# Normalisation, transposes and copies of the output projection moved to other steps of the interleaving plan

## What was changed

The front of a group with n tiles has 2n+1 "out" steps of weight 7, where it had 2n+2 of weight 6. On the odd step of a tile VectorE now adds the residual, waits for ScalarE's square and square root, and normalises the tile in the same step. On the next even step TensorE transposes the tile, ahead of the next tile's first matmuls, and ScalarE copies the transposed tile out. "out" is taken from the list of steps that VectorE and ScalarE hold back until after the next pair. The order on the DMA queue of SyncE follows. The function that decides which pairs sum both rows on VectorE is unchanged, and still counts an "out" step as long.

```diff
@@ front_steps
-    steps += [(("out", g, p), 6.0) for p in range(2 * n + 2)]
+    steps += [(("out", g, p), 7.0) for p in range(2 * n + 1)]
@@ trail (the walk of VectorE and ScalarE)
-                if step[0] in ("in_unit", "gate", "out", "q", "sco") and expert and expert[0] == "pair":
+                if step[0] in ("in_unit", "gate", "q", "sco") and expert and expert[0] == "pair":
                     left.append(step)
@@ SyncE, out_
-            elif half == 1 and j < n:
+            elif half == 1:
                 ...
                 sp.wait_ge(s_x1, t + 1)
                 sp.dma_start(x1[rows(t), :], xy[t % 2][:T, :]).then_inc(s_spill[t % 2], 16)
-            elif half == 0:
-                j -= 1
-                t = GROUPS[g][j]
-                T = width_of(t)
                 sp.wait_ge(s_h2, t + 1)
                 sp.dma_start(h_sp[rows(t), :], hn[t % 2][:T, :]).then_inc(s_spill[t % 2], 16)
@@ TensorE, out_
+            if half == 0 and j:
+                t = GROUPS[g][j - 1]
+                T = width_of(t)
+                pe.wait_ge(s_h2, t + 1)
+                if t:
+                    pe.wait_ge(s_hT2, t)
+                for dt in range(DT):
+                    ins = tr_(PC[:, dt * 128:dt * 128 + T], hn[t % 2][:T, dt * 128:(dt + 1) * 128], c.ident[:T, :T])
+                ins.then_inc(s_otr, 1)
             if j < n:
                 ...
                 ins.then_inc(s_omm, 1)
-            if half == 1 and j:
-                (the same transposes of tile j - 1)
@@ ScalarE, out_
-            if half == 1 and j < n:
+            if half == 0 and j:
+                t = GROUPS[g][j - 1]
+                T = width_of(t)
+                act.wait_ge(s_otr, t + 1)
+                nc.scalar.copy(hT_out[:, :, (j - 1) * 128:(j - 1) * 128 + T], h3(PC[:, :], DT)[:, :, :T])\
+                    .then_inc(s_hT2, 1)
+            if half == 1:
                 ... (Square into s_osq, Sqrt into s_ostd, as before)
-            if half == 1 and j:
-                (the same copy of tile j - 1)
@@ VectorE, out_
-            if half == 1 and j < n:
+            if half == 1:
                 ... (residual add into s_x1, as before)
-            if half == 0 and j:
-                j -= 1
-                t = GROUPS[g][j]
-                T = width_of(t)
                 dve.wait_ge(s_ostd, t + 1)
                 link(nc.vector.reciprocal(stat[:T, NT + t, 2:3], stat[:T, NT + t, 1:2]))
                 ... (normalisation into hn, s_h2, as before)
```

More of the change, by code:

```diff
@@ L1120, in out_ @@
                 ins.then_inc(s_omm, 1)
-            if half == 1 and j:
-                t = GROUPS[g][j - 1]
-                T = width_of(t)
[L1124 to L1129, removed]
         def q_(g, r):
```

## The program it belongs to

```
h = rmsnorm(x, g_attn)
... three branches (gated linear attention, forgetting attention, memory attention) from h @ w_in
mix = sum over branches of sigmoid(gates_b) * (branch_b @ w_branch_b)      # "gate" steps
x = x + mix @ w_out                                                        # "out" steps
hf = rmsnorm(x, g_ffn)                                                     # "out" steps
# channel mixer on hf: product keys, 8 heads, 16 experts each
q = hf @ peer_w_q ; s = q . sub_keys                                       # "q" and "sco" steps
per head: top 16 of each side, top 16 of the 256 sums, softmax g           # pieces of "pick"
y = x + sum_k g_k * gelu(u[idx_k] . hf) * v[idx_k]                         # "pair" entries
```

## Where the time went without the edit

| | |
|---|---|
| time, median of 3 runs | 4114.73 us (4108.81 to 4114.79) |
| profiled execution, its own time | 4108.81 us |
| its span in the profile | 4107.0 us |
| TensorE busy | 3083.7 us (75%) |
| VectorE (DVE) busy | 3022.2 us (74%) |
| ScalarE (ACT) busy | 1514.5 us (37%) |
| GpSimd (POOL) busy | 1242.5 us (30%) |
| moved by DMA | 1457.92 MB, mean 355 GB/s, of it the gathers of expert rows 1140.92 MB |
| mean granted TensorE clock | 0.864 |

### Profiler output for the unedited kernel

One profiled execution on the slowest core, in us unless ns is written; L12 is line 12 of the kernel. 1 busy time (PEld: TensorE's weight loads), 2 busy tenths in 40 slices (PEclk: granted clock), 3 DMA queues, 4 the chain that ended last, 5 costly groups with the idle time before them and its releaser, 6 DMA issues. The chain is left out here.

```text
span 4107.0 us, 33704 instructions
## 1 busy us (share of the span) xinstructions
PE 3083.7 (75%) x9987; PEld 1707.2 (42%) x9987; DVE 3022.2 (74%) x6242; ACT 1514.5 (37%) x3581; POOL 1242.5 (30%) x1122
## 2 busy tenths in 40 slices
PE   7686768977957769886786776677877577777766
PEld 3483446753434445443332434335535223222221
DVE  1215677668967869977888897788998867676686
ACT  1212354323245645422313654454441233333333
POOL 0002122223312223222333332462333444444433
PEclk9798878988967879997897867778988799999999
DMA  5378868999977888999999998899999999999998
GB/s 217 147 273 335 318 243 335 369 394 358 421 277 283 333 324 356 390 390 378 388 419 345 358 341 321 299 383 395 407 417 396 361 421 421 417 418 414 400 373 364
DMA packets 251579, 1457.92 MB, mean 355 GB/s; under 512 B 40116, under 2 KB 74932, under 8 KB 99524
## 3 DMA queue, kind: packets, MB, share of 16 engines
q0 software_dynamic: 156672, 1140.92, 69.9%
q1 hardware_dynamic: 94724, 314.85, 20.1%
HBM read 1403.66 MB, written 52.01 MB: 354 GB/s over the span
## 5 line engine op out<-in xcount | busy, mean ns | idle before, releaser
L1847 POOL DMA_INDIRECT c_ring<-in_uv,l_idx x1088 | 1235.6, 1136 | 2841.0 <-DVE l_ysb L1752 1682.9
L1200 PE MATMUL c_p_y<-c_ring,l_diag 128*128 128x512 f32 (+1 forms) x2104 | 1183.4, 706 | 491.2 <-ACT l_diag L1386 480.5
L1736 DVE CUSTOM_DVE_ANT_0 c_ring<-c_ring,l_h_cur 128x1024 f32<-128x1024 f32 x1088 | 1301.7, 1221 | 313.3 <-DMA c_ring<-in_uv,l_idx 305.6
L1200 PEld LDWEIGHTS c_p_y<-c_ring,l_diag 128*128 128x128 f32 (+1 forms) x2104 | 417.5, 213 | 1105.9 <-ACT l_diag L1386 666.7
L1375 ACT ACTIVATE l_gel<-l_dots 128x2 f32<-128x2 f32 x544 | 110.7, 203 | 1696.9 <-DVE l_dots L1736 1695.7
L1752 DVE SCALAR_TENSOR_TENSOR l_ysb<-c_ring,l_wgt,l_ysb 128x1024 f32<-128x1024 f32 x562 | 721.1, 1283 | 17.3 <-issue 1.3
L1375 ACT ACT_TABLE_LOAD x213 | 273.3, 1283 | 74.0 <-DVE l_dots L1736 70.3
L1142 PE MATMUL c_PC<-c_area 128*128 128x128 f32 (+3 forms) x1024 | 260.9, 419 | 36.8 <-DVE c_area L1670 17.3
L1378 ACT ACTIVATE l_wgt<-l_gel,l_gw 128x1 f32<-128x1 f32 x1088 | 261.3, 287 | 17.8
L885 PE MATMUL c_PB<-c_area 128*128 128x451 f32 (+1 forms) x576 | 229.7, 555 | 9.2 <-DMA c_area<-in_w_in 9.2
L1142 PEld LDWEIGHTS c_PC<-c_area 128*128 128x128 f32 x1024 | 186.1, 204 | 108.8 <-issue 23.4
(11 more groups left out here) (278 smaller groups left out, 3539.4 us busy)
## 6 DMA issues: line engine op xcount, KB each, us to landing
c_area<-in_w_gb SPq DMA_DIRECT2D x32, 2304.0 KB, 11.9
c_area<-in_w_in SPq DMA_DIRECT2D x32, 1804.0 KB, 11.3
c_area<-in_w_q SPq DMA_DIRECT2D x16, 2048.0 KB, 10.7
c_ring<-in_uv,l_idx POOLq DMA_INDIRECT x1088, 10.6
c_area<-in_w_out SPq DMA_DIRECT2D x8, 2048.0 KB, 10.7
proj<-c_area SPq DMA_DIRECT2D x64, 225.5 KB, 7.4
c_area<-proj SPq DMA_DIRECT2D x8, 1288.0 KB, 7.5
c_area<-in_x_all SPq DMA_DIRECT2D x16, 512.0 KB, 10.3
```

The costliest lines, as they stand in the source:

```text
L1200: ins = mm_(p_y[:T, e * 512:(e + 1) * 512], diag[:, j, :T], ring[:, j, D + e * 512:D + (e + 1) * 512], start=r == 0 and q == 0 and k == 0, ...
L1736: ins = nc.vector.tensor_tensor_reduce(out=ring[:, j, 0:D], in0=ring[:, j, 0:D], in1=h_cur[i % 2][:, :], scale=1.0, scalar=0.0, op0=ALU.mu ...
L1847: nc.gpsimd.indirect_dma_start(out=ring[:, j, :], out_offset=None, in_=t_in["uv"][:, :], in_offset=bass.IndirectOffsetOnAxis(ap=idx[:, hea ...
```

## Expected

It took VectorE, 93% busy beside the last group's out steps, to set the pace there. Stalls of 42 us x 2/3, less 4 us for fewer rows, gave +24 us, so 4139 us, range 4112 to 4166 us.

## Measured

The kernel now needs 1.4% more time.

The changed kernel takes 4175.14 us (median of 4 runs, 4167.65 to 4178.12) against 4114.76 us (4108.81 to 4117.44): a ratio of 1.0144 (taken over all ten of its executions, 4151.21 to 4181.24 us), with a 95% interval from 1.0118 to 1.0170, so it is 60 us slower. The profiled execution has a span of 4175.1 us, against 4107.0.

A forecast was written before the change was run, and what follows sets the result against it.

The forecast's parts named there:

- The prediction said slower: For the whole kernel: a time of 4139 us, +24 us, with a chance of slower of 0.74.
- 2.8 us per tile for the wait for the root: At eight tiles beside pairs: VectorE stands idle from the end of the add to the end of the root, 2.8 us.
- the term of 2.5 us per tile for the added wait ahead of the add: At eight tiles beside pairs: the add comes before its matmuls are done, a wait up to 5 us, mean 2.5 us.
- in the same stalls: Second group: TensorE, waiting for the normalised tile before its transposes, may lose as much, but within VectorE's stalls.
- the third of the stalls, 14 us, counted as absorbed: Out steps beside pairs: a third of VectorE's 42 us of stalls is taken up by the three pairs gathered ahead.
- The DMA share of 1.01: Beside the out steps: DMA share already 1.01, cited where part of the stalls was counted as absorbed by pairs gathered ahead.
- a gain of 4 us: Three groups, one out step fewer each: up to three pairs sum one row less on VectorE, 3 x 1.28 = 4 us.
- 42 - 4: Eight tiles beside pairs: 8 x 5.3 = 42 us of idle VectorE; against it 4 us for fewer rows to sum.
- The way to the other side: Out-step stretches: gathers bind, the ring catches up every stall, shorter chain gains some 15 us, 4100 us; chance of faster 0.12.

## Review

### Why the prediction was wrong: it named the waits, and mis-sized or left out three terms

The main cause of the 60 us (4114.8 to 4175.1 us, ratio 1.0144, 1.0118 to 1.0170) is idle time of VectorE in the out steps. At the eight tiles that stand beside expert pairs, its wait ahead of the residual add grew from 26.1 to 61.4 us and its wait for ScalarE's root from 2.8 to 22.6 us, 55 us in all, while its busy time stayed (3022.2 and 3020.7 us). By the starts of the pairs, 50.5 of the 68.1 us between the two profiles are lost in the out steps of the three groups. With the old sum of the weights put back, so that all steps other than out steps stand beside the same pairs as before, the kernel still took 1.0115 (1.0090 to 1.0141) of the time of before, 47 us. By parts:

- Residual add, root and normalisation in one step, with the transposes ahead of the next tile's matmuls: alone 1.0060 (1.0037 to 1.0083), 25 us.
- Out steps no longer held back until after the next pair: 1.0115 less 1.0060 on top of that, 23 us; 18 us by putting the hold-back back in the changed kernel (1.0100), and 16 us taken away alone in the kernel before (1.0039, 1.0006 to 1.0073).
- The new sum of the weights, which moves other steps to other pairs: alone in the kernel before 1.0043 (1.0023 to 1.0062), 18 us; undone in the changed kernel 12 us, which isn't clear of noise.

The parts add up to 53 to 66 us, against 60. They aren't quite clean: the single step with the old sum of the weights also lost 12 to 14 us between the pairs 24 and 40, outside the out steps, where the changed kernel lost 10.6 (more on this under what stays open).

Point by point:

- The prediction said slower, with VectorE's waits for the root and for the matmuls as the cause. That held.
- It took 2.8 us per tile for the wait for the root, from the end of the add to the end of the root in the old timeline. The trace shows 2.82 us at each of the nine tiles; it is new at seven of the eight beside pairs, 19.8 us against the 22.4 counted. 1.28 us of it is ScalarE's table load between square and root. The Trainium skill, "ScalarE: Activation LUTs", section What ACT_TABLE_LOAD costs, gives 1283 ns for the load, and the trace agrees (1283 ns at all nine); the drain of about 1380 ns that the section adds for each switch isn't seen here, where the root starts 0.01 us after the load has ended.
- The first step that failed is the term of 2.5 us per tile for the added wait ahead of the add. Measured, it is (61.4 - 26.1) / 8 = 4.4 us, so 35 us and not 20. The prediction looked at the old timeline, where TensorE runs one half after the other. It named TensorE's wait for the normalised tile and put it "in the same stalls". But TensorE idles for 5.6 us ahead of the transposes, so the next tile's matmuls start late, and VectorE waits for them again at the next add. With the transposes moved behind the first half of the matmuls, the waits at the five adds that follow another tile of their group fell from 31.8 to 10.1 us and the time fell by 18 us (ratio 1.0100, 1.0075 to 1.0125).
- The second is the third of the stalls, 14 us, counted as absorbed by the three pairs gathered ahead. The dots' wait for their gathers fell by 7.6 us only, from 305.6 to 298.0. Of the 55 us of new waits, 50.5 show as lag right behind the out steps. Behind the fourth group's the lag stays to the end (63 to 68 us). Behind the third group's some 14 us come back between the pairs 240 and 340, but not out of the ring, for the dots waited as long for their gathers there as in the kernel before (26.6 and 27.3 us); what gave them back isn't shown. The DMA share of 1.01 in the last group's out steps was no sign of gathers that run ahead of VectorE. VectorE was 93% busy there, and the ring's gathers wait for VectorE to free their slots (in the page before, its sums of expert rows end 1682.9 of the 2841.0 us that GpSimd stood idle ahead of gathers). When VectorE waited, the DMA engines moved 350 GB/s instead of 416 in the last group and 285 instead of 382 in the third. With the 14 us left in, the prediction's own terms give 42 - 4 = 38 us of loss.
- The third is the plan. The prediction gave it a gain of 4 us, for up to three pairs with one expert row less on VectorE. The rows fell by one, from 562 to 561. What the sum of the weights does to the steps that aren't named in the diff was not in the sum at all. They are dealt out in proportion to the total, and with only the sum changed 21 of them stand beside another pair, 13 of them attention steps, and the kernel took 18 us more. In its profile 12.8 us of that are lost between the pairs 120 and 136, where a wait of VectorE for attention scores grew from 1.7 to 12.7 us, and 10.0 between the pairs 24 and 40. The changed kernel shows the same two losses, 12.9 us (with 12.6 us of that wait) and 10.6 us.
- With the measured sizes the terms add up to 35 (adds) + 20 (root) - 1 (one row less) + 12 to 18 (plan) = 66 to 72 us, against 60 measured, so 6 to 12 us of them didn't reach the end.
- The way to the other side, that the gathers bind and every stall is caught up, is ruled out by the time and by the same fall in GB/s.

What stays open: how much of the plan's cost the old sum of the weights would give back in the changed kernel (12 us measured, within noise), and why the load of the second group's normalised tokens takes longer around the pairs 24 to 40. It landed 8.2 us after its issue in the kernel before, and TensorE stood idle for 2.00 us ahead of the gate matmuls that need it. In four kernels with the new sum of the weights it took 13.2 to 14.3 us, with 10.1 to 11.2 us of idle time, and in two kernels with the single step and the old sum 22.2 and 23.8 us, with 17.5 and 19.2 us.

### What to carry to other kernels

In a kernel where one engine walks an interleaved plan, the distance between producer and consumer in that engine's own order is what hides another engine's latency: put independent work (here the next pair) between an add and the normalisation that needs its root, and between issuing matmuls and reading them, and put a wait for another engine behind the work that doesn't need it. Before a stall is called absorbed, look at who frees the buffers: where the stalled engine itself frees them, as VectorE does here, the transfers slow down with it (416 to 350 GB/s), though the DMA share stood at 1.01. When steps are dealt out by weight, a changed weight moves steps all over the stage, so time it alone.

### What the runs showed of the hardware

In the changed kernel TensorE waits 5.6 us for the normalised tile ahead of the transposes of seven tiles. The granted clock is at 0.50 in the transposes behind each of these waits. At four tiles the wait is new; at the other three TensorE waited 5.7 to 10.1 us in the kernel before too, and its transposes took the same 1.97 us. Stretches of the changed kernel around the third group's second tile (the wait is 1791 to 1797, the transposes 1797 to 1799; the next is 1813 to 1819, with its transposes from 1819 to 1821):

```profile
core 0: us, PE busy (x) PEld busy (x) DVE busy (x) ACT busy (x) POOL busy (x), PEclk, DMA share, GB/s
...
1791.00:1797.00 6.00, 0.58 (x2) 0.00 (x0) 2.52 (x3) 4.01 (x5) 0.00 (x0) 0.75 0.22 89
1797.00:1799.00 2.00, 1.79 (x9) 1.79 (x10) 2.00 (x4) 0.00 (x0) 0.00 (x0) 0.50 0.52 211
1799.00:1803.00 4.00, 4.00 (x9) 1.77 (x9) 3.91 (x5) 1.58 (x4) 0.21 (x1) 0.77 0.49 156
1803.00:1808.00 5.00, 5.00 (x13) 2.17 (x12) 3.81 (x6) 0.68 (x3) 2.20 (x3) 1.00 0.67 225
...
1819.00:1821.00 2.00, 1.60 (x8) 1.60 (x9) 2.00 (x4) 0.13 (x1) 0.00 (x0) 0.50 0.40 166
1821.00:1825.00 4.00, 4.00 (x7) 1.77 (x6) 3.91 (x5) 1.58 (x4) 0.02 (x1) 0.54 0.12 48
```

A granted clock of 0.50 is the lower level, 1.2 GHz, and 1.00 is 2.4 GHz. The eight transposes took 1.97 us after the wait, against 1.04 us where TensorE came to them from matmuls, and the two halves behind them took 14.81 and 15.65 us, against 13.90 in the kernel before, where the clock stayed at 1.00:

```profile
1766.72 13.90 PE L1118 MATMUL c_PA<-c_area 128*128 128x512 f32 x32
```

So at these two tiles a wait of 5.6 us cost TensorE another 1.8 and 2.7 us (0.93 + 0.91 and 0.93 + 1.75). The Trainium skill, "TensorE: Matmul & The Clock Gate", section What's actually happening, has 1.2 GHz as the clock of an idle or cold array, and the trace agrees with its 0.50.

The load of the second group's normalised tokens, 1024 KB at the same place of the plan, landed 8.2 us after its issue in the kernel before, 13.7 with the new sum of the weights alone, and 23.8 in the changed kernel with the old sum. No run shows why.
